# A home of its own and an earlier fetch for the triangular matrices of an eight-core attention and delta-rule block

**Trace summary.** One profiled execution on the slowest core, in us unless ns is written; L12 is line 12 of the kernel. 1 busy time (PEld: TensorE's weight loads), 2 busy tenths in 40 slices (PEclk: granted clock), 3 DMA queues, 4 the chain that ended last, 5 costly groups with the idle time before them and its releaser, 6 DMA issues.

```text
span 770.8 us, 9680 instructions; the slowest of 8 cores (744.2 to 770.8 us)
## 1 busy us (share of the span) xinstructions
PE 651.9 (85%) x3618; PEld 530.3 (69%) x3618; DVE 454.8 (59%) x723; ACT 313.0 (41%) x510; POOL 130.5 (17%) x116
## 2 busy tenths in 40 slices
PE   4392999979999998998796886999989766799896
PEld 1131999868888883465464576998978626799885
DVE  0449944687866631335689711677533556788874
ACT  0544732614144425433543531231211034777653
POOL 0032000111111110132299210022211002000000
PEclk9785999978888887899987998999999889799999
DMA  8984063064546323142300056411234377599981
GB/s 258 326 305 151 1 219 110 1 192 150 191 151 218 110 80 110 55 149 70 72 1 0 11 134 219 110 55 55 83 142 161 134 258 263 182 333 347 335 304 53
DMA packets 50496, 117.52 MB, mean 152 GB/s; under 512 B 16816, under 2 KB 35428, under 8 KB 39188
## 3 DMA queue, kind: packets, MB, share of 16 engines
q1 hardware_dynamic: 49876, 113.77, 45.1%
q0 software_dynamic: 288, 2.62, 1.0%
q10 hardware_dynamic: 288, 0.52, 0.2%
HBM read 108.99 MB, written 7.42 MB: 151 GB/s over the span
## 4 chain that ended last, share of the span: by engine, by line
PE 64%; DVE 12%; DMA 11%; ACT 6%; issue 5%; SPq 1%; DVEq 0%; ACTq 0%
PE ps L1879 14%; PE ps L1786 12%; DMA slots<-wring 9%; PE ps L1802 6%; PE ps L1857 5%; PE ps L2087 4%; PE ps L1818 4%; PE ps L1793 2%; PE ps L1934 2%; PE ps L2055 2%; DVE xu L1332 2%; PE ps L1953 2%; PE ps L1782 2%; PE ps L1967 1%; PE ps L1941 1%
## 5 line engine op out<-in xcount | busy, mean ns | idle before, releaser
L1726 DVE TENSOR_TENSOR wlo<-slots,whi 128x2048 fp32r<-128x2048 f32 x36 | 82.4, 2292 | 27.1 <-ACT whi L1259 26.7
L1259 ACT ACTIVATE whi<-slots 128x2048 fp32r<-128x2048 f32 x37 | 70.7, 1917 | 28.1 <-DMA slots<-wring 19.3
L1818 PE MATMUL ps<-whi,mT 128*128 128x256 f32 x416 | 78.0, 289 | 4.6 <-DVE mT L1732 1.5
L1879 PE MATMUL ps<-x_hi,wvk 128*128 128x434 f32 x192 | 75.0, 390 | 0.0
L1879 PE MATMUL ps<-x_hi,slot_lo 128*128 128x434 f32 x192 | 73.7, 384 | 0.0
L1879 PE MATMUL ps<-x_lo,wvk 128*128 128x434 f32 x192 | 73.6, 384 | 0.0
L1818 PEld LDWEIGHTS ps<-whi,mT 128*128 128x128 f32 x416 | 66.0, 196 | 5.5 <-issue 3.0
L911 POOL TENSOR_TENSOR t<-craw,cBk 128x1280 f32<-128x1280 f32 x8 | 29.1, 3638 | 190.8 <-DVE craw L1429 190.8
L1818 PE MATMUL ps<-wlo,mT 128*128 128x256 f32 x208 | 59.5, 286 | 0.0
L1833 PE MATMUL ps<-slots,scb 128*2 128x256 f32 x128 | 31.7, 412 | 24.7 <-DMA slots<-wring 24.7
L1553 DVE SCALAR_TENSOR_TENSOR QK<-slots,scb,QK 128x256 f32<-128x256 f32 x112 | 45.0, 481 | 0.0
(11 more groups left out here) (270 smaller groups left out, 1371.1 us busy)
## 6 DMA issues: line engine op xcount, KB each, us to landing
slots<-wring SPq DMA_DIRECT2D x85, 1024.0 KB, 7.8
xu<-xg SPq DMA_DIRECT2D x8, 651.0 KB, 23.2
d_U<-Ub SPq DMA_DIRECT2D x13, 256.0 KB, 2.3
Ul<-d_U SPq DMA_DIRECT2D x13, 256.0 KB, 3.4
vld<-d_vt SPq DMA_DIRECT2D x13, 256.0 KB, 3.5
m<-d_mod POOLq DMA_DIRECT2D x1, 2048.0 KB, 9.9
wck_raw<-wck SPq DMA_DIRECT2D x1, 1216.0 KB, 26.5
d_vt<-levels SPq DMA_DIRECT2D x4, 256.0 KB, 7.1
```

The costliest lines, as they stand in the source:

```text
L1259: act.activation(whi[n % NHI][:], w, ACT.Copy).then_inc(s_hi, 1)
L1726: dve.tensor_tensor(wlo[n % NLO][:], slot(SPLITS[n]), whi[n % NHI][:].bitcast(F32), ALU.subtract).then_inc(s_lo, 1)
L1818: mm = pe.matmul(ps[:, b, c * CW:(c + 1) * CW], stationary[:, x, k], w[y][:, k], start=(k == 0 and m == 0), stop=(k == KD - 1 and m == 2))
L1879: mm = pe.matmul(ps[:, b, 0:XCH], w[y][:, k], (x_hi, x_lo)[x][:, k, XCH * c:XCH * (c + 1)], start=(k == 0 and n == 0), stop=(k == KD - 1 a ...
```

**Timings so far.**

| | us |
|---|---|
| time, median of 3 runs | 778.72 |
| time, lowest to highest | 774.43 to 782.49 |
| profiled execution: span of its slowest core (5) | 770.8 |
| spans of all its cores | 744.2 to 770.8 |
| PE busy in that span | 651.9 (85%) |
| DVE busy | 454.8 (59%) |
| ScalarE busy | 313.0 (41%) |

**Computes.**

```python
o_mla = attend(q, k, v)                                   # 8 heads, 1280 keys
# delta rule, per chunk and head (the kernel's chunk is 128 tokens)
kk = einsum('cd,ed->ce', k_i, k_i)
a_mat = where(strict, kk * beta[:, None] * decay, 0) + eye
u, w = triangular_solve(a_mat, [v_i * beta, k_i * (beta * exp(gc))])
v_new = u - w @ S                                         # the scan's step
S = S * exp(g_last) + (k_i * exp(g_last - g)).T @ v_new
...
x = x + gate1 * rmsnorm(merge(o_mla, o_dn))
x = x + gate2 * rmsnorm((silu(u2 @ w_g) * (u2 @ w_u)) @ w_ffn_out)
```

**Change tried.** Ul leaves the group of tiles that lie over attention's tiles and gets SBUF beside them. SyncE issues the first four fetches of Ul, 256 KB each, right behind the gathers of the diagonal blocks, ahead of attention's larger part; at the first four tr0 it then issues none. The other nine fetches stay where they were.

```diff
         Ht = sb("Ht", [NBLK * NPB, 272], p2)
+        Ul = sb("Ul", [P, 4, DH, P], p2)
         p2.close()
...
-        VT, Wt, Ul = (sb(n, [P, 4, DH, P], d4) for n in ("VT", "Wt", "Ul"))
+        VT, Wt = (sb(n, [P, 4, DH, P], d4) for n in ("VT", "Wt"))
...
+            def inverse_load(n):
+                u = ORDER[n]
+                sp.dma_start(Ul[:, n % 4], d_U[u * DH:(u + 1) * DH].rearrange("h p n -> p h n")).then_inc(s_ul[n % 4], 16)
+
...
                     unit_store(NU - 2)
                     unit_store(NU - 1)
                     gather_blocks()
+
+                    for n in range(4):
+                        inverse_load(n)
                 elif kind == "spread":
                     spread_blocks()
                 elif kind == "tr0":
...
                         first_done(sp)
                     if n >= 4:
                         filled(sp, ("w1", ORDER[n - 4]))
-                    sp.dma_start(Ul[:, n % 4], d_U[u * DH:(u + 1) * DH].rearrange("h p n -> p h n")).then_inc(s_ul[n % 4], 16)
+                        inverse_load(n)
```

**Predicted.** The prediction took PE, idle at the end of attention until Ul's late fetch landed, as the bound. 6.4 + 1.5 less about 0.7 lost gave 7.2 us, 778.72 to 771.5 us, range 765.5 to 777.

**Effect.** The edit saved 1.4% of the run time.

| | before | after |
|---|---|---|
| time, median of 5 runs | 779.32 us | 767.29 us |
| ratio after to before, 95% interval | | 0.9855 (0.9815 to 0.9895) |
| profiled execution, span of its slowest core | 770.8 us (core 5) | 765.4 us (core 2) |
| profiled execution, its own time | none listed | 767.29 us |
| PE busy in that span | 651.9 us (85%) | 655.6 us (86%) |

The account below looks back on a forecast made before the run.

Parts of the forecast that it names:

- main cause: At the end of attention, PE idles 6.38 us for the late fetch of Ul; about 6.4 us go.
- new place of the fetches: Behind the gathers, where little else is transferred; the early fetches were charged nothing for possible delay.
- slow restart: The 32 products after PE's pause took 5.21 us against 3.74 for those behind; up to 1.5 us goes.
- 0.7 us go in the tail: In the tail, weight loads end some waits, so about 0.7 us of the gain was counted as lost.
- strongest case for slower: Denser work lowers TensorE's clock from 1.00 to 0.86 at 500 to 560 us: 9.3 more, about 780.1; slower by over 1%: 0.06.

**Why the prediction was right, and where it was off.**

**The main cause was named.** PE stood idle at the end of attention because the triangular matrices were fetched too late, and the change took that wait away. On the slowest cores the products with Ul start 6.54 us earlier after the transposes; 6.4 us were forecast. Holding PE there again without moving a transfer cost 5.3 us of time (772.83 against 767.55 us), and putting only the fetch back cost 8.7 (776.22). The forecast charged nothing for the new place of the fetches, and no cost of it shows: with only the fetch put back, the cores reached the first copy of the transposes to VT at 465.3 us in the mean, where those of the changed kernel measured beside it reached it at 465.5.

**The slow restart was a real term, and its size was low.** The forecast took up to 1.5 us from one core: the 32 products after the pause took 5.21 us there and take 3.74 now. Over eight cores they took 5.18 to 6.38 us before, so the term is 2.1 us in the mean, and the mean pause is 5.7 us, not 6.4. The sum hardly moves, because the two misses cancel: 7.8 us by the cores' mean, 7.9 by the one core that was read.

**No loss shows later, but one of 0.7 us would be too small to see.** The forecast let 0.7 us go in the tail. From its own first copy to VT to its own end, a core takes 301.2 us in the mean before and 293.5 after: 7.7 of the 7.8 us of pause and slow products arrive. With the late fetch put back it was 9.7 for 8.8, and with PE held 7.3 for 6.7, so such sums agree to about 1 us.

**The strongest case for slower did not happen.** It was that denser work would lower TensorE's clock later on. On the slowest cores the stretch from 500 to 560 us shows 1.00 before and after, and the tail from 615 to 690 us shows 0.86 both times. The 780.1 us that was given for this case leaves out the 0.7 us of loss that the forecast counts; with it the sum is 780.8.

**The size: 7.2 us were forecast; the timed medians differ by 12.0, and by 7.4 when both kernels ran again.** The changed kernel took 767.29 and 767.55 us in the two sets; the kernel before took 779.32 over 5 runs and 774.98 over 23. The forecast of 771.5 us is 4.2 us too high because it was counted from the 778.72 us of the first three runs; 774.98 less 7.2 would have been 767.8. The chances leaned to a change within 1% (0.52, against 0.42 for faster by more): the first set gave 1.5% faster, the second just under 1%. Why the first runs of the kernel before were slower than the later ones stays open: no granted clock of those runs is on record, and the one profiled execution was not like them. Every run that lists both took 1.8 to 2.3 us more than the span of its slowest core, so by an estimate that execution, with its span of 770.8 us, took about 773 us. The 4.3 us are in the measurement of the kernel before, and no experiment puts them down to the change.

**Why the wait was there at all.** SyncE issues the transfers in the order of one list. The fetch stood behind the weight load that waits for the fourth projection, so it was issued only at 467.21 us, when the transposes were already running, and it then came behind weight loads still under way: it held 7.68 us of the chain, where the median fetch of Ul lands in 3.4. The Trainium skill, page "DMA: Bandwidth & Descriptors", section "Queues, rings and completion order", says that each transfer engine takes a queue's descriptors in ring order; the trace agrees, since the weight load issued just ahead took 7.1 us to land and the fetch right behind it those 7.68, with the transfer engines 91% busy from 466 to 475 us. With the fetch put ahead of those four weight loads and nothing else changed, in the old home, the kernel took 767.50 us, the same as with the full change. So the late place in the queue was the whole cause; the new home only makes an even earlier place possible.

**What to carry to other kernels.**

Look in the queue of the engine that issues transfers for a small fetch that is needed now and stands behind large loads that are needed later, above all where those loads wait for work to finish. Swapping the two was worth as much here as new memory and a fetch 90 us earlier. When a wait of TensorE is priced, add the slow products behind it: here some 2 us on top of a pause of 4 to 7.

**What the runs showed of the hardware.**

The slow restart added 2.0 to 2.5 us, in the means of the cores, to pauses of 4.7 to 6.2 us, and it varied. After pauses of 3.62 to 7.01 us, in three kernels on eight cores each, the same 32 products took 5.18 to 6.71 us, against 3.74 without a pause; a longer pause did not mean slower products (5.21 us after 6.38, 6.70 after 4.97). The Trainium skill, page "TensorE: Matmul & The Clock Gate", section "Part 1: The HAM clock gate", says that idleness sets the array to half its clock and activity releases it; the granted clock agrees, at 0.84 in the nine busy microseconds behind the pause and 1.00 where there was none.

A shorter pause can do the same. In the scan, PE waits 2 to 3 us on several cores of both kernels. The changed kernel on its slowest core, from the timeline:

```profile
571.15 2.05 PE L1794 MATMUL ps<-rr,V 128*128 128x128 f32 x8 [2.53 <-issue]
572.99 1.72 PE L1794 MATMUL ps<-VT,Ul 128*128 128x128 f32 x8
574.55 1.06 PE L1794 MATMUL ps<-vn,kst 128*128 128x128 f32 x8
```

The kernel before on its slowest core:

```profile
578.14 1.13 PE L1786 MATMUL ps<-rr,V 128*128 128x128 f32 x8 [2.34 <-issue]
579.10 1.06 PE L1786 MATMUL ps<-VT,Ul 128*128 128x128 f32 x8
```

After 2.53 us of idleness eight products took 2.05 us and the next eight 1.72, against 1.13 and 1.06 after 2.34 us. That is 1.6 us more from a wait of nearly the same length; the granted clock is 0.58 from 571 to 575 us in the changed kernel and 1.00 from 578 to 582 in the kernel before.

The length of the wait does not decide it. In the kernel before, cores 0 to 3 wait 2.42 or 2.43 us for one step of the scan (SF), and the eight 128x128 products behind that wait take 2.08, 1.16, 2.05 and 1.16 us. What decides it, no run here shows. Such slow restarts stand in both kernels, so the 1.6 us on the changed kernel's slowest core are not shown to be a cost of the change.
